# A hybrid decoder layer on eight cores: the attention's projections cut into units and spread over its steps, its preparation placed at the end of the first stage, and three smaller moves

### Which function is being tuned?

```
xn   = rmsnorm(x, pre_mix_norm)
proj = xn @ w_in                     # rq rk rv rg (512 each), cq 384, ckv 256, kr 32
rq, rk = rope(rq), rope(rk) * 128**-0.5
ry   = retention_chunkwise(rq, rk, rv)            # 4 heads of 128, chunks of 128 rows
ret  = silu(rg) * head_groupnorm(ry, ret_gn_w)
q    = rmsnorm(cq, mla_q_norm) @ w_uq             # 8 heads of 64 + 32 with rope
k, v = rmsnorm(ckv, mla_kv_norm) @ w_ukv          # 8 heads of 64 each; k gets rope(kr), shared
h    = x + rmsnorm(concat[ret, causal_attention(q, k, v)] @ w_o, post_mix_norm)
hn   = rmsnorm(h, pre_ffn_norm)
h    = h + rmsnorm((silu(hn @ w_gate) * (hn @ w_up)) @ w_down, post_ffn_norm)
out  = h + rmsnorm(p @ w_ple_proj, ple_norm) * sigmoid(h @ w_ple_gate + b_ple_gate)
```

### What does the change do?

1. **Stage 1.** VM is scaled by ACT (a_vm in place of v_vm). `group_stats` goes from the end of s = 1 to s = 2 behind VE, and `group_norm` to the end of s = 2; the root of the group norm stands behind VM on ACT. On ACT the copy of cq stands ahead of the root `deviation`. The rope key is written twice side by side by POOL (krst 128 columns wide a block in place of 96), so that ACT's copy gives both halves of KT_A.
2. **Small vectors.** The loads of mla_kv_norm, mla_q_norm, ret_gn_w and pre_ffn_norm stand in SP's queue behind w_in and the first two blocks of x_all, ahead of the third block.
3. **Preparation.** The pad (now one POOL memset and four ACT copies), its 16 turns on PE, DVE's copies of them and the scaling of the weights stand at the end of stage 1. SP copies the rope key to two places in place of five.
4. **Attention.** Five items stand ahead of step 0, each in a bank of its own; ACT evacuates the two v items and does one exp of one element ahead of step 0. The other items are cut into **units** (a k has 2, a v 4, a q 3, an o 1), and a loop over the steps keeps a running account of PE's room beside the exp: it emits units while there is room, and in any case when an item is needed within four steps. Scores and values wait for the items that they need, one by one.
5. **Mix.** `norm_h` is done by ACT (L1218), DVE keeps its reciprocal.

The diff, cut to its core:

```diff
 sp_stage1:
+        e.dma_start(out=kvn, in_=mla_kv_norm.rearrange("(k p) -> p k", p=128), ...).then_inc(d_an, 16)
+        ... qn, gnw, pfn alike
         for n in range(2, NB):
             e.wait_ge(a_sx, n - 1)
             e.dma_start(out=XS[n % 2], in_=x_all[n * 128:(n + 1) * 128, :]).then_inc(d_x[n % 2], 16)
 pe_stage1, end:
         retained(NCH - 1)
+        e.wait_ge(g_pad, 1)
+        e.wait_ge(a_pad, 4)
+        for ib in range(NOWN):
+            ins = e.transpose(out=banks[ib // 4][...], in_=pad[:, ib, :], identity=identf)
 act_stage1:
+            if s >= 1:
+                e.wait_ge(v_ve, n + 1)
+                if s == 3:
+                    e.wait_ge(p_u, n - 1)
+                e.activation(out=VM[s % 2], in_=VE[s], func=AF.Copy, scale=bef[...]).then_inc(a_vm, 1)
+            if s == 2 and c >= 1:
+                e.wait_ge(v_gn, c)
+                e.activation(out=gnst[:, 36:40], in_=gnst[:, 32:36], func=AF.Sqrt).then_inc(a_gn, 1)
...
             if s == 2:
+                e.wait_ge(p_tcq, c + 1)
+                e.copy(out=cq3[...], in_=banks[6]...).then_inc(a_cq, 1)
                 if c + 1 < NCH:
                     deviation(c + 1)
 dve_stage1, end:
+        for b in range(4):
+            e.wait_ge(p_pad, b + 1)
+            e.tensor_copy(out=cs[:, b * 512:(b + 1) * 512], in_=banks[b])
+        e.wait_ge(d_an, 32)
+        e.wait_ge(d_aw, 16 * 7)
+        ... w_ukv and w_uq scaled, rope columns copied
 the plan:
+    UNITS = {"k": 2, "v": 4, "q": 3, "o": 1}
+    COST = {"k": 216, "v": 116, "q": 216, "o": 130}
+    for t in range(NT):
+        pe = 4 * (n2 * 0.43 + (57 if kc2 >= 2 * g2 else 0)) + (232 if width(t) == 256 else 116)
+        spare = min(max(spare, -100.0), 150.0) + 0.9 * ((915 if width(t) == 256 else 490) - pe)
+        while True:
+            ... take the first waiting item, or go on with the half done one,
+            ... unless spare <= 0 and it is needed later than t + 4
+            units_at[t].append((len(items) - 1, u))
+            spare -= COST[o[2][0]]
 pe_stage2:
         for t in range(NT):
             if t + 2 < NT:
                 scores(t + 2)
             values(t)
-            for w in items_at(t):
-                item(w)
+            for w, u in units_at[t]:
+                unit(w, u)
 act_mix:
+        def norm_h(j):
+            e.wait_ge(v_rh, j + 1)
+            if j >= 2:
+                e.wait_ge(p_hT, j - 1)
+            e.activation(out=HN[j % 2], in_=HX[j % NHX], func=AF.Copy, scale=st_h(j)[:, 3:4]).then_inc(a_hn, 1)
```

More of the change, by code:

```diff
@@ L856, in build_program, with width, needed_at @@
[L856 to L861 removed]
+    UNITS = {"k": 2, "v": 4, "q": 3, "o": 1}
+    COST = {"k": 216, "v": 116, "q": 216, "o": 130}
+    def width(t):
+        h, g, kc = steps[t]
+        return 128 if kc == 2 * g + 1 else 256
+    def needed_at(it):
+        kind, h, i = it
+        if kind == "q":
+            return max(0, first_step(h, 2 * i) - 2)
+        g = i // 2
+        t = first_step(2 * h, g) + i
+        return max(0, t - 2) if kind == "k" else t
@@ new lines, in build_program, with bank_of @@
+    assert not waiting and half_done is None
+    NIT = len(items)
+    place = {it: w + 1 for w, it in enumerate(items)}
+    by_act = [w for w in range(PRO) if items[w][0] == "v"]
+    count = [w + 1 - len([x for x in by_act if x <= w]) for w in range(NIT)]
+    place = {it: count[w - 1] for it, w in place.items()}
+    MADE = max(w for it, w in place.items() if it[0] != "o")
+    KV_MADE = max(w for w, it in enumerate(items) if it[0] in "kv") + 1
+    def bank_of(w):
+        return banks[w] if w < 4 else banks[6 + w % 2]
@@ L863, in last, with finished_at @@
+    def finished_at(t):
+        return [w for w, u in units_at[t] if u + 1 == UNITS[items[w][0]]]
     def last(t):
@@ L969, in values @@
                 e.wait_ge(v_on, r - 1)
+            if ("v", h // 2, kc) not in [items[w] for w in by_act]:
+                made(place[("v", h // 2, kc)])
             e.wait_ge(a_exp, t + 1)
@@ L990, in pe_stage2 @@
             values(t)
-            for w in items_at(t):
-                item(w)
+            for w, u in units_at[t]:
+                unit(w, u)
     def act_stage2(e):
+        for w in by_act:
+            kind, h, i = items[w]
+            e.wait_ge(p_it, w + 1)
+            p4 = bank_of(w).rearrange("p (j a d) -> p j a d", j=4, a=2)
+            e.copy(out=VS[0][:, 4 * i:4 * i + 4, 0:64], in_=p4[:, :, 0, :])
+            e.copy(out=VS[1][:, 4 * i:4 * i + 4, 0:64], in_=p4[:, :, 1, :]).then_inc(a_it, 1)
+        e.activation(out=junk[:, 0:1], in_=epsc, func=AF.Exp)
         for t in range(NT):
```

304 lines of the change are left out of this document (142 added, 162 removed).

### What does the profiler show before the change?

One profiled execution on the slowest core, in us unless ns is written; L12 is line 12 of the kernel. 1 busy time (PEld: TensorE's weight loads), 2 busy tenths in 40 slices (PEclk: granted clock), 3 DMA queues, 4 the chain that ended last, 5 costly groups with the idle time before them and its releaser, 6 DMA issues. The chain is left out here.

```text
span 1863.1 us, 39002 instructions; the slowest of 8 cores (1854.0 to 1863.1 us)
## 1 busy us (share of the span) xinstructions
PE 1610.6 (86%) x13984; PEld 980.6 (53%) x13984; DVE 762.0 (41%) x1684; ACT 985.6 (53%) x1474; POOL 465.3 (25%) x521
## 2 busy tenths in 40 slices
PE   0599999999948998899899888775999999999998
PEld 0255555555536787777777666332444444444443
DVE  0377677776756253044045010475122222121233
ACT  2545545556425988988989989442122121121243
POOL 2366666566450000000000310333011020010134
PEclk9999999999977999999999999888999999999999
DMA  8544435444151000000000745567622030130662
GB/s 207 192 105 112 114 103 126 103 114 114 47 72 17 2 2 2 2 2 2 2 3 2 124 70 88 177 223 172 117 69 96 1 129 35 38 126 1 181 226 113
DMA packets 55176, 159.81 MB, mean 86 GB/s; under 512 B 15408, under 2 KB 17456, under 8 KB 51760
## 3 DMA queue, kind: packets, MB, share of 16 engines
q1 hardware_dynamic: 35440, 116.11, 19.2%
q0 software_dynamic: 19552, 41.23, 13.6%
HBM read 162.37 MB, written 33.55 MB: 105 GB/s over the span
## 5 line engine op out<-in xcount | busy, mean ns | idle before, releaser
L1000 ACT ACTIVATE arena<-ps 128x1024 bf16<-128x1024 f32 x576 | 533.4, 975 | 62.5 <-PE ps L960 32.8
L256 PE MATMUL ps<-arena 128*128 128x512 bf16 (+2 forms) x1920 | 377.1, 352 | 85.1 <-DVE arena L570 64.8
L960 PE MATMUL ps<-arena 128*128 128x256 bf16 (+1 forms) x2304 | 353.6, 266 | 61.6 <-ACT arena L1000 49.1
L256 PEld LDWEIGHTS ps<-arena 128*128 128x128 bf16 x1920 | 183.0, 98 | 263.5 <-issue 101.5
L960 PEld LDWEIGHTS ps<-arena 128*128 128x128 bf16 x2304 | 197.8, 97 | 132.0 <-issue 104.0
L975 PE MATMUL ps<-arena 128*128 128x65 bf16 x4352 | 224.8, 193 | 3.4 <-issue 2.9
L975 PEld LDWEIGHTS ps<-arena 128*128 128x128 bf16 x4352 | 202.8, 97 | 13.0 <-issue 1.4
L1408 ACT ACTIVATE arena<-ps 128x512 f32<-128x512 f32 x88 | 52.7, 599 | 240.3 <-PE ps L1337 240.3
L1335 PE MATMUL ps<-arena 128*128 128x512 bf16 x704 | 169.2, 381 | 2.4 <-DVE arena L1478 1.7
L1337 PE MATMUL ps<-arena 128*128 128x512 bf16 x704 | 167.5, 378 | 0.0
L1357 PE MATMUL ps<-arena 128*128 128x512 bf16 x704 | 154.5, 378 | 5.4 <-DVE arena L1458 5.4
(11 more groups left out here) (204 smaller groups left out, 2134.0 us busy)
## 6 DMA issues: line engine op xcount, KB each, us to landing
arena<-x_all SPq DMA_DIRECT2D x80, 512.0 KB, 3.6
arena<-x_turned POOLq DMA_DIRECT2D x16, 1024.0 KB, 8.9
hs<-arena SPq DMA_DIRECT2D x28, 512.0 KB, 3.6
arena<-hs SPq DMA_DIRECT2D x28, 512.0 KB, 5.8
arena<-w_in SPq DMA_DIRECT2D x8, 1360.0 KB, 14.6
out<-arena SPq DMA_DIRECT2D x16, 512.0 KB, 2.7
end<-arena SPq DMA_DIRECT2D x12, 512.0 KB, 3.6
arena<-end SPq DMA_DIRECT2D x12, 512.0 KB, 14.2
```

What stands on the lines that cost most here:

```text
L256: ins = e.matmul(bank[:, 0:ncols], lhsT=xt[:, kc, t], rhs=w_in3[:, kc, c0:c0 + ncols], start=(kc == 0), stop=(kc == 7))
L960: ins = e.matmul(ps[:, c0:c0 + n], lhsT=KTS[h % 3][:, blk * 128:(blk + 1) * 128], rhs=QT3[:, h % 2, q], start=True, stop=(kc < 2 * g))
L1000: e.activation(out=PTS[t % 3][:, 0:n], in_=pairs[t % 2][:, 0:n], func=AF.Exp).then_inc(a_exp, 1)
```

### How long did it take before?

| what | us |
|---|---|
| median of 3 runs (lowest, highest) | 1866.86 (1863.76, 1985.44) |
| the profiled execution | 1865.08 |
| its span (slowest core; fastest core) | 1863.1 (1854.0) |

### What happened to the run time?

New time over old: 0.9682, so faster.

The changed kernel took 1807.24 us in the median of three runs (1805.61 to 1807.34), against 1866.86 for the kernel before. The ratio is 0.9682 with a 95% interval of 0.9663 to 0.9701: faster by 3.2%. The forecast was 1805 in a range of 1782 to 1840. The total is right within 3 us; the terms are not all right.

A forecast was written before the change was run, and what follows sets the result against it. Bounds: ACT's exps in attention, hand-overs in the mix, a nearly full PE with waits in stage 1. Sum: 1865.1 + 4 - 19 - 12 - 9 - 24 = 1805.1 us, range 1782 to 1840.

The forecast's parts named there:

- Start, +4: Start of the kernel: the four small loads delay the third block of x_all and the first rope, 4 us slower.
- Stage 1, -19: Stage 1: PE's waits for rope and cq go, POOL's chain then limits chunks to 27.45 us; 19 us less.
- The second rival: Stage 1 gains nothing because another link holds the chunk at 28.7 us; total 1824 us, chance 0.14.
- Passage, -12: Between stage 1 and attention: earlier preparation, faster weight scaling and five items for nine bring the first exp 12 us earlier.
- Attention, -9: Attention: units hide beside the exps, saving three quarters of 12 us of ACT idle time; 0.71 per group stays.
- Mix, -24: Mix: without h's scaling on DVE a block takes 4.6 us, set by transfers, for 11.5 of 16 blocks; 24 us less.
- the first rival: Mix: DMA engines reach only 0.85 of their time, a block takes 5.4 us; total 1814 us, chance 0.14.
- The third rival: Scaling on ACT gains nothing, taking 2.25 us instead of 1.04, in mix and stage 1; total 1835 us, chance 0.08.
- the rival on the slower side: Attention: units stall PE waiting for DVE to free banks; about 1870 us or over 1904, chance 0.06.

The follow-up runs named there:

- e3: Changed kernel with the four small vector loads put behind the twentieth block of x_all on SyncE's queue: 1806.1 us, ratio 0.9675.
- e1: Changed kernel with PT (masked scores) made on VectorE ahead of the group norm and row statistics in stage 1: 1796.0 us, ratio 0.9623.
- e9: Changed kernel with PT ahead of group norm, mask loaded early, small loads later, and GpSimd's rope angles cut for earlier KB and gate: 1784.6 us, ratio 0.9571.
- e2: Changed kernel with the attention mask loaded at the end of stage 1 and scaled by VectorE ahead of the five items: 1795.7 us, ratio 0.9624.
- e4: Changed kernel with each attention item computed whole at its last unit's step, order of items kept: 1824.5 us, ratio 0.9777.
- e5: Changed kernel with the mix's scaling of h back on VectorE, in its earlier place and form: 1837.6 us, ratio 0.9841.
- e6: As e5, but VectorE does the scaling of h as a TENSOR_TENSOR instead of a TENSOR_SCALAR: 1842.7 us, ratio 0.9869.
- e7: Changed kernel with VM scaled by VectorE again, behind the reciprocal of ckv: 1814.08 us in one execution.
- e11: As e9, with PT between group norm and row statistics: 1782.3 us, ratio 0.9561. Its rival B: rope key, carried state or x_all blocks hold the chunk.

### Why the prediction came out right, and where its steps were wrong

**Start, +4:** it measured +2.6, between the ends given, and e3 takes 2.5 back in this stretch.

**Stage 1, -19:** wrong. Two readings of the step hold: the two waits did go, and with PT moved a chunk comes to 27.54, where the step had 27.45 (e1). That GpSimd's chain is what stops it there isn't shown: e9 brought KB and the gate forward in that chain and the chunk stayed, at 27.59. The sentence that failed is "What is late next is POOL". VectorE was late next, with PT behind group statistics, group norm and row statistics, and 0.97 us of wait a chunk went to it. I followed the moved instructions and not PT, which kept its place in VectorE's queue, 9.4 us behind the same point, and which the two waits had covered. The two instructions of the row statistics on 4 columns, 0.14 to 0.16 us each in chunks where GpSimd is still, took 2.03 together beside its additions. The second rival, no gain in stage 1, is nearly what happened, with another link than it named.

**Passage, -12:** 8.5. The scaling of the weights, the opening and the five items went as worked out or better. The step failed in "What is late next" again: the mask load and its landing do not occur in it at all. Before, it was issued at the same place, landed in 5.9 us and was there when it was wanted, because the first scores came later. e2 shows its price, 8.9 us.

**Attention, -9:** 15.5, beyond the term's end of -12. The mechanism holds: the 12 us of late exps that the step put down to whole items are the 40 waits of 0.3 us, of which the cut removed 35, some 10.5 us. The term was mis-sized at what it took as fixed. Of the 0.71 at each group's end, 0.61 is left, by the new order (e4); over 63 groups that is an estimated 6 us. Against it, waits over 0.55 us grew from 12.5 to 17.8 us behind the first exp. On core 2 all of ACT's idle time from first to last exp is 53.0 us, against 61.6 before, 8.6 less. Another 5 is busy time, which fell although the exps are the same 576. Of nine runs of eight exps listed before, four took 7.70 us and five 7.80 to 8.02; after, all took 7.66 to 7.69. One of the five, and one after:

```profile
686.99 7.89 ACT L1000 ACTIVATE arena<-ps 128x1024 bf16<-128x1024 f32 x8 [0.21 <-PE ps L960]
```

```profile
589.71 7.69 ACT L1057 ACTIVATE arena<-ps 128x1024 bf16<-128x1024 f32 x8 [0.41 <-PE ps L1008]
```

So a listed run of exps can hold gaps too small to be listed, and "busy" was not all work. That this is the whole of the 5 us is not shown.

**Mix, -24:** 29.8, of which 6.7 in the last blocks behind the loop, where I had counted nothing. The period was ACT's 4.4 in the quiet stretch (forecast 4.4 for ACT), not the 4.6 of the transfers; over the whole loop it is 71.7 / 15 = 4.8, with the waits on transfers named above. The DMA engines ran at 0.90 of their time, so the first rival's 0.85 as a ceiling falls.

**Scaling on ScalarE.** ACT's scaling of h took 1.15 us beside GpSimd, VectorE's 2.86 (e5) or 3.40 (e6). VM took 0.71 on ACT, and moving it off VectorE was worth 0.37 us a chunk (e7). With GpSimd still, h took VectorE 0.75, so what decides for h is whether GpSimd works beside it. The third rival falls. The Trainium skill, page "ScalarE: Activation LUTs", section "Rules for kernel authors", says to use VectorE and not ScalarE for a multiplication. For h beside GpSimd these rows go the other way; for VM the time does, though its price on a quiet VectorE, 0.38, is the lower one. The measurements decide.

**The units** hardly stalled TensorE: on core 2 a unit waited for DVE's copy out of a bank in 5 places, 4.3 us in all, and the rival on the slower side falls.

**Still open:** what would take stage 1 under 27.5 us a chunk. In e9 and e11 the wait went from one of three links (gate, group norm, rope behind row statistics) to the next and the chunk stayed. Whether these links or something else that e11's rival B names hold it is not shown; moving the row statistics away from the third block was not tried.

### What carries over to other kernels?

When a wait is removed, look for what it used to cover, an instruction further back in a queue or a transfer: both misses here were the next link, and both were mended by a move of a few lines (e1, e2). A sum that is right by total can hide terms that are wrong by a factor of four, so compare stage by stage. Fill work in pieces as small as the gap beside the bounding engine: in the same order the projections cost 17 us more whole than cut.

### What did the runs show of the hardware?

Some VectorE instructions that read SBUF alone stood until GpSimd's addition beside them had ended: a TENSOR_SCALAR on 128 x 1024 took 0.75 alone and 2.86 beside it, one on 128 x 4 took 1.0 in place of 0.16, and a TENSOR_TENSOR on 128 x 1024 3.40 in place of 1.23 (e6). A RECIPROCAL kept its 0.18 and an instruction with an input in PSUM its 1.22. Loads in four-byte pieces landed after 8.8 to 10.3 us ahead of a stream of blocks, 4.9 to 11.0 within it (e3). A load of 256 KB needed 13.3 us to land when it was issued behind two on-chip copies of 1 MB, and 5.9 when issued ahead of smaller ones, in the kernel before.
